# The square norms of queries and keys: the mean and one square moved from ScalarE to VectorE, and two attention steps moved by half a chunk

**Trace summary.** How to read it: one execution, slowest core, us unless ns; L and a number is a source line. 1 busy time by engine, 2 the same in 40 slices (tenths; PEclk the granted TensorE clock), 3 DMA queues, 4 the chain that set the end, 5 groups by cost and what they waited for, 6 DMA issues and landing times.

```text
span 925.1 us, 18380 instructions
## 1 busy us (share of the span) xinstructions
PE 905.7 (98%) x7367; PEld 879.0 (95%) x7367; DVE 754.5 (82%) x1042; ACT 498.3 (54%) x765; POOL 49.5 (5%) x87
## 2 busy tenths in 40 slices
PE   8999999999999999999999999999899999999998
PEld 7899999999999989999999999999899999999786
DVE  5998989988899789897987777887989896667444
ACT  6456747665575457664654444536344565444431
POOL 5000000000001000010000010100000000000000
PEclk9999999999999999999999999999999999999999
DMA  8887375656659837575478888884588567765541
GB/s 279 277 274 269 103 245 201 220 193 227 227 183 337 291 121 256 181 259 195 138 240 277 294 280 288 336 315 146 168 258 259 186 204 248 251 207 181 182 136 47
DMA packets 132126, 207.67 MB, mean 224 GB/s; under 512 B 4710, under 2 KB 109536, under 8 KB 126944
## 3 DMA queue, kind: packets, MB, share of 16 engines
q1 hardware_dynamic: 123968, 156.47, 50.7%
q0 software_dynamic: 8064, 50.34, 15.6%
q10 hardware_dynamic: 32, 0.01, 0.0%
HBM read 205.75 MB, written 1.05 MB: 224 GB/s over the span
## 4 chain that ended last, share of the span: by engine, by line
PE 81%; DVE 13%; ACT 3%; issue 2%; DMA 1%; ACTq 0%; SPq 0%; DVEq 0%
PE bank L1646 22%; PE bank L1647 22%; PE bank L1648 22%; DVE w_lo L970 4%; PE bank L1798 2%; ACT w_hi L574 2%; DVE ada_acc L986 1%; PE bank L1717 1%; PE bank L1715 1%; DVE conv L1122 1%; PE bank L1726 1%; PE bank L1691 1%; DMA w_raw<-in_w_in 1%; DVE scr L1004 1%; PE bank L1683 1%
## 5 line engine op out<-in xcount | busy, mean ns | idle before, releaser
L970 DVE TENSOR_TENSOR w_lo<-w_raw,w_hi 128x1024 fp32r<-128x1024 f32 x294 | 352.5, 1222 | 98.3 <-ACT w_hi L574 97.0
L574 ACT ACTIVATE w_hi<-w_raw 128x1024 fp32r<-128x1024 f32 x294 | 305.1, 1055 | 223.8 <-PE bank L1648 209.5
L1646 PE MATMUL bank<-act_hi,w_hi 128*128 128x256 f32 x1312 | 367.3, 280 | 4.8 <-DVEq L1619 3.4
L1647 PE MATMUL bank<-act_lo,w_hi 128*128 128x256 f32 x1312 | 363.4, 277 | 0.0
L1648 PE MATMUL bank<-act_hi,w_lo 128*128 128x256 f32 x1312 | 363.4, 277 | 0.0
L1646 PEld LDWEIGHTS bank<-act_hi,w_hi 128*128 128x128 f32 x1312 | 247.0, 188 | 6.4 <-DVEq L1619 3.7
L1647 PEld LDWEIGHTS bank<-act_lo,w_hi 128*128 128x128 f32 x1312 | 247.2, 188 | 0.4 <-issue 0.2
L1648 PEld LDWEIGHTS bank<-act_hi,w_lo 128*128 128x128 f32 x1312 | 247.2, 188 | 0.0
L986 DVE SCALAR_TENSOR_TENSOR ada_acc<-ada_raw,silu_c,ada_acc 128x2048 f32<-128x2048 f32 (+1 forms) x56 | 114.4, 2042 | 5.4 <-DMA ada_raw<-in_w_ada 4.6
L1646 PE MATMUL bank<-hid_hi,w_hi 128*128 (+1 forms) x352 | 98.4, 280 | 0.9 <-DVE w_lo L970 0.9
L1647 PE MATMUL bank<-hid_lo,w_hi 128*128 (+1 forms) x352 | 97.2, 276 | 0.0
(11 more groups left out here) (307 smaller groups left out, 1387.8 us busy)
## 6 DMA issues: line engine op xcount, KB each, us to landing
w_raw<-in_w_gate_up SPq DMA_DIRECT2D x44, 1024.0 KB, 5.1
ada_raw<-in_w_ada POOLq DMA_DIRECT2D x40, 1024.0 KB, 5.4
w_raw<-in_w_down SPq DMA_DIRECT2D x33, 1024.0 KB, 4.9
w_raw<-in_w_in SPq DMA_DIRECT2D x23, 1024.0 KB, 7.3
w_raw<-in_w_up SPq DMA_DIRECT2D x22, 1024.0 KB, 5.3
w_raw<-in_w_qkv SPq DMA_DIRECT2D x12, 1024.0 KB, 7.5
w_raw<-in_w_out SPq DMA_DIRECT2D x8, 1024.0 KB, 6.9
ada_raw<-in_w_ada POOLq DMA_DIRECT2D x16, 512.0 KB, 4.7
```

The costliest lines, as they stand in the source:

```text
L574: act.activation(unit(w_hi, u), raw_half(c, h), ACT.Copy).then_inc(hi_ready, 1)
L970: dve.tensor_tensor(unit(w_lo, u), raw_half(c, h), unit(w_hi, u).bitcast(F32), ALU.subtract).then_inc(lo_ready, 1)
L1646: pe.matmul(dst, a_hi, b_hi, start=start, stop=False, skip_group_check=True)
L1647: pe.matmul(dst, a_hi, b_lo, start=False, stop=False, skip_group_check=True)
```

**Starting point.**

| what | value |
| --- | --- |
| time, median of 3 runs | 926.34 us (925.02 to 926.68) |
| profiled execution, its own time | 926.68 us |
| its span | 925.1 us |
| PE busy | 905.7 us, 98% |
| DVE busy | 754.5 us, 82% |
| ACT busy | 498.3 us, 54% |
| chain that ended last | PE 81%, DVE 13%, ACT 3% |

**Computes.**

```python
def rms_norm(x, gain):
    xf = x.astype(jnp.float32)
    y = xf * lax.rsqrt(jnp.mean(xf * xf, axis=-1, keepdims=True) + EPS)
    return (y * gain.astype(jnp.float32)).astype(x.dtype)

def moba_attention(h, w_qkv, w_o, q_gain, k_gain):
    qkv = (h @ w_qkv).reshape(B, S, 3, N_HEADS_2, HEAD_DIM_2).transpose(2, 0, 3, 1, 4)
    q = rms_norm(qkv[0], q_gain) * (HEAD_DIM_2 ** -0.5)
    k = rms_norm(qkv[1], k_gain)
    v = qkv[2]
    ...
    p = softmax(where(causal, q @ k.T, -inf))
    o = p @ v
    return o @ w_o
```

**Change tried.** For every q and k chunk, ACT no longer makes a and t. DVE makes a = -0.5 (mean + eps) straight from PSUM in the new `head_mean`, after the split of the same half; ACT then makes y = exp(-0.5 ln(-2a)) from that tile; and DVE squares y in `head_norm`. PE's next sum of squares waits for `head_mean` alone. The Newton step has the other sign and scale, so the constants 0.25 and -3 become 1 and 1.5. In the lists, the transposes of head 6 come after half (11, 1) instead of (12, 0), and head 0's product with v after (5, 0) instead of (5, 1).

```diff
--- before.py
+++ after.py
@@ -53,8 +53,8 @@
 TURN_BANKS = (6, 7, 4, 5)
 KEYS_PLACED, VALUES_PLACED = {0: 2, 4: 5, 8: 8, 12: 10}, {0: 3, 4: 6, 8: 11, 12: 12}
 SCORES2 = [(3, 0), (4, 0), (5, 0), (6, 0), (8, 0), (9, 0), (11, 0), (11, 1)]
-PROBS2 = [(4, 0), (5, 0), (6, 0), (7, 0), (9, 0), (10, 0), (12, 0), (12, 1)]
-VALUES2 = [(5, 1), (6, 0), (8, 0), (8, 1), (11, 0), (11, 1), (12, 1), (13, 1)]
+PROBS2 = [(4, 0), (5, 0), (6, 0), (7, 0), (9, 0), (10, 0), (11, 1), (12, 1)]
+VALUES2 = [(5, 0), (6, 0), (8, 0), (8, 1), (11, 0), (11, 1), (12, 1), (13, 1)]
 
 ADA_AT1 = [(3, 0), (4, 0), (4, 1), (7, 0), (7, 1), (8, 0), (11, 0), (11, 1)]
 ADA_OUT1, ADA_AT2_0, ADA_IN3 = 8, 18, 40
@@ -326,7 +326,6 @@
         qk_ss = sem("qk_ss")
         qk_a = sem("qk_a")
         qk_ln = sem("qk_ln")
-        qk_e = sem("qk_e")
         qk_y = sem("qk_y")
         qk_norm = sem("qk_norm")
         v2_ready = sem("v2_ready")
@@ -414,10 +413,6 @@
 
             b = 6 if p == 2 and i is None else 2 * (p % 2)
             return bank[b], bank[b + 1]
-
-        def head_bank(n):
-
-            return bank[7][:, 0:4] if n % 2 else bank[7][:]
 
         def raw_tile(n, hi):
 
@@ -891,16 +886,11 @@
 
             def head_rms(n):
 
-                a, y, t = (h_a[:], h_y[:], h_t[:]) if n % 2 == 0 else (q_rms[:, 0, :], q_rms[:, 1, :], q_rms[:, 2, :])
-                act.wait_ge(qk_ss, n + 1)
-                if n >= 2:
-                    act.wait_ge(qk_norm, n - 1)
-                act.activation(a, head_bank(n), ACT.Identity, bias=eps[:], scale=1.0 / P).then_inc(qk_a, 1)
-                act.activation(y, head_bank(n), ACT.Ln, bias=eps[:], scale=1.0 / P).then_inc(qk_ln, 1)
+                a, y = (h_a[:], h_y[:]) if n % 2 == 0 else (q_rms[:, 0, :], q_rms[:, 1, :])
+                act.wait_ge(qk_a, n + 1)
+                act.activation(y, a, ACT.Ln, scale=-2.0).then_inc(qk_ln, 1)
                 act.wait_ge(qk_ln, n + 1)
-                act.activation(y, y, ACT.Exp, scale=-0.5).then_inc(qk_e, 1)
-                act.wait_ge(qk_e, n + 1)
-                act.activation(t, y, ACT.Square).then_inc(qk_y, 1)
+                act.activation(y, y, ACT.Exp, scale=-0.5).then_inc(qk_y, 1)
 
             def attend2(c, half):
                 for h in heads_at(VALUES2, c, half):
@@ -1326,7 +1316,7 @@
             def silu():
 
                 dve.wait_ge(vec_ready, 4)
-                dve.tensor_scalar(qk_gain[:], vec[:, 0, V_QG:V_QG + 1], vec[:, 0, V_KG:V_KG + 1], 0.25 * float(P) ** -0.5,
+                dve.tensor_scalar(qk_gain[:], vec[:, 0, V_QG:V_QG + 1], vec[:, 0, V_KG:V_KG + 1], float(P) ** -0.5,
                                   ALU.mult, ALU.mult)
                 dve.tensor_tensor(final_sq[:], vec[:, 0, V_FINAL:V_FINAL + KT], vec[:, 0, V_FINAL:V_FINAL + KT], ALU.mult
                                   ).then_inc(final_sq_r, 1)
@@ -1499,17 +1489,23 @@
             split_unit(QKV + 1, 1)
             final_scale()
 
+            def head_mean(n):
+
+                dve.wait_ge(qk_ss, n + 1)
+                a, src = (h_a[:], bank[7][:]) if n % 2 == 0 else (q_rms[:, 0, :], bank[7][:, 0:4])
+                dve.tensor_scalar(a, src, -0.5 / P, -0.5 * EPS, ALU.mult, ALU.add).then_inc(qk_a, 1)
+
             def head_norm(n):
 
                 dve.wait_ge(qk_y, n + 1)
                 a, y, t = (h_a[:], h_y[:], h_t[:]) if n % 2 == 0 else (q_rms[:, 0, :], q_rms[:, 1, :], q_rms[:, 2, :])
-                dve.wait_ge(qk_a, n + 1)
+                link(dve.tensor_tensor(t, y, y, ALU.mult))
                 link(dve.tensor_tensor(t, t, a, ALU.mult))
                 if n % 2:
-                    link(dve.scalar_tensor_tensor(q_rstd[:, n // 2, :], t, -3.0, y, ALU.add, ALU.mult))
+                    link(dve.scalar_tensor_tensor(q_rstd[:, n // 2, :], t, 1.5, y, ALU.add, ALU.mult))
                     dve.sem_inc(qk_norm, 1)
                 else:
-                    link(dve.scalar_tensor_tensor(t, t, -3.0, y, ALU.add, ALU.mult))
+                    link(dve.scalar_tensor_tensor(t, t, 1.5, y, ALU.add, ALU.mult))
                     dst = k2[:, 2 * (n // 2):2 * (n // 2) + 2, :]
                     dve.scalar_tensor_tensor(dst, dst, qk_gain[:], t.rearrange("p (t n) -> p t n", n=T),
                                              ALU.mult, ALU.mult).then_inc(qk_norm, 1)
@@ -1549,6 +1545,8 @@
                         dve.tensor_copy(v2[:, :, CW * n:CW * (n + 1)], bank[c % 2][:].rearrange("p (t n) -> p t n", n=T)
                                         ).then_inc(v2_ready, 1)
                     split_unit(QKV + c + 2, h)
+                    if h == 0 and c - 1 in QK_AT:
+                        head_mean(QK_AT.index(c - 1))
                     attend2(c, h)
                     if 2 <= c < 6:
                         final_residual(2 * (c - 2) + h)
@@ -2120,14 +2118,13 @@
                 pe.wait_ge(qk_sq, n + 1)
                 if n:
                     pe.wait_ge(qk_a, n)
-                    pe.wait_ge(qk_ln, n)
                 else:
                     pe.wait_ge(mod_done, 2)
                 if n % 2 == 0:
-                    ins = pe.matmul(head_bank(n), ones[:], h_sq[:], start=True, stop=True)
+                    ins = pe.matmul(bank[7][:], ones[:], h_sq[:], start=True, stop=True)
                 else:
                     for m in range(4):
-                        ins = pe.matmul(head_bank(n)[:, m:m + 1], h_sq[:, m * P:(m + 1) * P], ones[:, 0:1], start=True, stop=True)
+                        ins = pe.matmul(bank[7][:, m:m + 1], h_sq[:, m * P:(m + 1) * P], ones[:, 0:1], start=True, stop=True)
                 ins.then_inc(qk_ss, 1)
 
             def attend2(c, half):
```

**Predicted.** The prediction took TensorE to bound the second attention, with VectorE short of room. VectorE's added 5.5 us, partly taken up by some 3 us idle, summed to 0 to 2.2 us more, likeliest 1.2: 927.5 us, range 925.7 to 929.4.

**After the run.** Run time went up by 0.94%.

The changed kernel took 934.45 us (933.42 to 934.94, 4 runs), against 925.68 us (924.25 to 926.68) for the kernel before: a ratio of 1.0094, 95% interval 1.0081 to 1.0108, so 8.8 us slower. Its profiled span is 933.4 us, against 925.1 us.

The account below looks back on a forecast made before the run.

Parts of the forecast that it names:

- TensorE is the limit of the stage, ScalarE has room, VectorE little: Second attention, 342 to 437 us: TensorE stands still once, 1.1 us; VectorE's larger idle times are 3.2 and 5.7 us.
- Nothing that ScalarE loses lies on the path: Second attention: the change takes about as much from ScalarE as it gives VectorE, none of ScalarE's loss on the path.
- VectorE gets 5.5 us more: Four key chunks: one 128x512 PSUM read and one product each, 4 x 1.37 us; only some 3 us idle takes that up.
- half (5, 0) about 1.6 us late: Second attention: VectorE was estimated to come to this half about 1.6 us late, with the added work.
- head 2's probabilities: Behind half (5, 0) on VectorE, transposed by TensorE at 382.61: forecast to come about 1 us late.
- VectorE reaches the last value copy up to 1 us late: Copy at 423.50 before: later halves give some back, VectorE up to 1 us late, lengthening TensorE's one wait.
- Head 6's earlier transposes fill at most 0.3 us: At the wait for the last value copy: head 6's transposes, 0.33 us, fill part of that wait at best.
- the likeliest case: Whole kernel: 1.2 us more, 927.5 us; chance of slower by over 0.2% 0.35, within 0.2% 0.57.
- The rival: VectorE's idle time takes up everything added, earlier transposes fill 0.3 us of the wait: 926.0 us; no separate chance given.

**Why the prediction missed.**

The main cause: the change put VectorE, which was busy for 94.8 of the 106.7 us of the second attention, ahead of ScalarE in ScalarE's own path. ScalarE's logarithm now waits for a mean that VectorE makes at the end of a backlog; ScalarE works in order, so the squares of the next chunk come late, TensorE waits for those, and its clock falls after the wait. With that one wait put alone on the kernel before, the time was 934.76 us against 926.08, as much as the whole change (934.45 against 925.68). A second part is VectorE's added work: with the wait turned round, so that VectorE's mean follows ScalarE's logarithm, and all the work left in, the kernel took 930.26 us against 926.08, and with the two moved attention steps put back as well 930.67 against 925.78. The two prices do not add up (8.7 and 4.9 us, together 8.8). One reason is that the wait put alone held TensorE longer than the change does (2.36 and 2.73 us, against 1.57 and 1.62). Another may be that VectorE catches up while TensorE stands still; that was only argued.

The Trainium skill, "PSUM — Partial Sum Buffer", section "Engine vs sequencer instructions", says that ScalarE's and VectorE's queues are strictly first in, first out. The trace agrees: ScalarE did no later work in the 4.61 us that its first logarithm waited for VectorE.

The prediction, point by point:

- TensorE is the limit of the stage, ScalarE has room, VectorE little. This held for the kernel before: TensorE had a single wait of 1.05 us in the stage.
- Nothing that ScalarE loses lies on the path, so its side of the handoff was priced at nothing. True of the work, and it was the step that failed: the prediction counted what moved from engine to engine and not who now waits for whom. ScalarE lost 1.3 us of work per k chunk and stood idle for 23.4 us ahead of its logarithms; the squares behind them came late, and TensorE waited 1.57 and 1.62 us for those. The row to look at was not a duration but the order of VectorE's program: an ada product of 2.34 us and two remainders of 2.35 us together stood ahead of the first mean, which came at 350.84, when ScalarE had been free from about 347.
- VectorE gets 5.5 us more, some 3 us of idle time take part of it, and 0 to 2.2 us come out. The work was sized right (683 and 686 ns for the forecast 690 and 684), its price was not: alone it cost 4.9 us of the whole time and 4.1 us in the stage. What the idle time takes was the term that was mis-sized here. VectorE was forecast to reach half (5, 0) about 1.6 us late; with its work alone its weight remainder there began 32.2 us into the stage, against 29.2 before, so 3.0 us late, which is about what had been added by then (2 x 1.37 us and some small pieces), and 34.0 us in the changed kernel, 4.8 us late. The place was wrong too: head 2's probabilities were 3.0 us late in the run with the work alone and yet not waited for, as TensorE was late by then itself; copies of v and squares of q and k were waited for.
- VectorE reaches the last value copy up to 1 us late, and the last wait gets that much longer. The wait's size held: 0.47 + 1.34 us in place of 1.05. Its ground did not: with VectorE's work alone that copy began 4.3 us later in the stage than before, and the wait was 1.18 us, as TensorE had already lost time at earlier waits.
- Head 6's earlier transposes fill at most 0.3 us. They brought nothing: with the two attention steps moved and nothing else changed the kernel took 926.02 us against 926.08.
- The clock was in no term of the sum. It took 3.4 of the 8.2 us by which the stage grew.

So the direction of the likeliest case (927.5 us, slower) was right, though the larger chance (0.57) stood on a change within 0.2%, and the size was not: 8.8 us, where the sum said 1.2 and allowed 2.2. The rival, that VectorE's idle time takes up all of the added work, is refuted by the 930.67 us that the kernel took with VectorE's added work alone.

**What to carry to other kernels.**

When work moves from an engine with room to one without, look first at the new wait it creates: an engine that ran ahead is now tied to the place of the other one in its program, and everything behind it in its own program is late with it. Ask of each such handoff how far behind the producing engine is at that very point, and whether the consumer has anything on TensorE's path behind it. The Trainium skill, "Perfetto Trace Analysis", section "Optimizing Scalar/DVE Operations", says that handing some work to ScalarE may make sense when VectorE is saturated. This change went the other way, and the runs agree: VectorE's added work by itself, 5.5 us and some small pieces, cost 4.9 us.

**What the runs showed of the hardware.**

The granted clock of TensorE fell to 0.50 after a single wait of 1.57 us, and again after one of 1.62 us, in the midst of dense work, and came back while products ran; each stretch lost 1.7 us, more than the wait before it. Both waits stood ahead of a q chunk's sum of squares, eight products of one column each that took 1.05 us in all. The length of a wait does not settle it. Waits of 0.75, 1.05, 1.34 and, at 671 us of the changed kernel, 2.81 us were followed by full clock. At that last place the kernel before waited 3.01 us and lost 1.7 us at half clock, and the kernel with ScalarE's new wait added and nothing else, which waited 3.01 us there as well, lost nothing. In this same kernel a wait of 2.36 us at a q chunk's sum was followed by some 6.8 us at half level (3.4 us lost), and where the wait was added for the first k chunk only, one of 2.27 us by 3.4 us (1.7 us lost). The Trainium skill, "TensorE: Matmul & The Clock Gate", section "What's actually happening", says that the throttled state is the default and activity releases it. The windows agree: 0.50 under products issued back to back, then 1.00.
